# GpSimd takes eight of fifteen scan steps; lag kernels stored as shifted copies, Toeplitz matrix and residual rows read in long pieces

## The edit

GpSimd runs scan steps 1 to 8 of the own tokens, three, three and two of them ahead of its first three chain steps, and VectorE waits for a semaphore before it goes on with step 9. Ahead of its fourth chain step GpSimd writes the lag kernels to DRAM, 8 shifted copies of each of the four parts (32 DMAs; before, 4 DMAs from ScalarE's queue). The Toeplitz matrix is read in 8 DMAs of 16 rows of 16 KB (before, 16 DMAs of 512-byte pieces). The residual rows are appended to the input on the host and read in one DMA.

```diff
-    kb_dram = nc.dram_tensor("kb_dram", [NPAIR * 32, LAGS * HD], F32).ap()
+    kb_dram = nc.dram_tensor("kb_dram", [CH, HD, G * P], F32).ap()
...
-        for c0, n, o in ((C_OWN, OWN, 0), (C_OCTX, OCTX, OWN)):
-            sp.dma_start(view(xres, o, [[TOK, KT], [1, n]]), dview(A["x"], c0, [[KT * NTOK, P], [NEAR, KT], [1, n]])).then_inc(sem("xres_in"), 16)
+        sp.dma_start(view(xres, 0, [[1, KT * TOK]]), dview(A["x"], KT * NTOK, [[XROW, P], [1, KT * TOK]])).then_inc(sem("xres_in"), 16)
...
+        def lag_windows(n):
+
+            pool.wait_ge(sem("kb_evac"), n + 1)
+            for w in range(CH):
+                nc.gpsimd.dma_start(dview(kb_dram, w * HD * G * P + 8 * n * P, [[P, 8], [G * P, HD], [1, P]]),
+                                    kbp[n][:, w * HD:w * HD + P]).then_inc(sem("kb_out"), 16)
+
+        def scan(lo, hi):
...
+                TT(t3, li, cur(True), ALU.mult).then_inc(sem("pool_step"), 1)
+                n_pool[0] += 1
+                step(TT(h3, lr, cur(False), ALU.mult))
+                step(TT(t3, t3, nxt, ALU.add))
+                step(TT(nxt, h3, t3, ALU.add))
+
         pool.wait_ge(sem("chain_ready"), 1)
+        pool.wait_ge(sem("v_evac"), 8)
         for i in range(LINK):
+            if i == LINK - 1:
+                for n in range(4):
+                    lag_windows(n)
+            else:
+                scan(*((1, 4), (4, 7), (7, 9))[i])
+            if i == LINK - 2:
+                pool.sem_inc(sem("scan_passed"), 1)
...
-        pool.wait_ge(sem("kb_out"), 64)
+        pool.wait_ge(sem("kb_out"), 64 * CH)
         pool.wait_ge(sem("taps"), 2)
-        rk = LAGS * HD
         for s in range(CH):
-            for par in range(2):
-                nc.gpsimd.dma_start(view(toep, par * P, [[2 * P, NPAIR], [1, P]], 16 * s, 16),
-                                    dview(kb_dram, par * 16 * rk + (CH - 1 - s) * HD, [[rk, 16], [32 * rk, NPAIR], [1, P]])).then_inc(sem("toep_in"), 16)
+            nc.gpsimd.dma_start(view(toep, 0, [[1, G * P]], 16 * s, 16),
+                                dview(kb_dram, (CH - 1 - s) * HD * G * P, [[G * P, HD], [1, G * P]])).then_inc(sem("toep_in"), 16)
...
-            act.wait_ge(sem("kb_evac"), n + 1)
-            nc.scalar.dma_start(dview(kb_dram, n * P * LAGS * HD, [[LAGS * HD, P], [1, LAGS * HD]]), kbp[n][:, :]).then_inc(sem("kb_out"), 16)
...
             if i < 5:
                 output_weights(2 * i - 2)
             else:
-                scan(*((1, 4), (9, 11))[i - 5])
+                if i == 5:
+                    dve.wait_ge(sem("scan_passed"), 1)
+                scan(*((9, 11), (12, 13))[i - 5])
...
             if i == 5:
-                scan(4, 9)
+                scan(11, 12)
             if i == 6:
                 far_step(i - 2)
-                scan(11, BL)
+                scan(13, BL)
```

More of the change, by code:

```diff
@@ L38 @@
 NTOK = NEAR + FAR * P
+XROW = KT * (NTOK + TOK)
 GROUP_OF = (0, 0, 0, 0, 1, 2, 2)
@@ L332, in far_in @@
             n = KT * P
-            sp.dma_start(view(xf[i % 2], 0, [[1, n]]), dview(A["x"], KT * NEAR + i * n, [[KT * NTOK, P], [1, n]])).then_inc(sem(f"xf{i % 2}_in"), 16)
+            sp.dma_start(view(xf[i % 2], 0, [[1, n]]), dview(A["x"], KT * NEAR + i * n, [[XROW, P], [1, n]])).then_inc(sem(f"xf{i % 2}_in"), 16)
         def rows_in(g):
@@ L346, in _ @@
         sp.dma_start(kc[:, 0:K_LATE], dview(A["consts"], 0, [[NK, P], [1, K_LATE]])).then_inc(sem("consts_in"), 16)
-        sp.dma_start(view(xW, 0, [[1, KT * NEAR]]), dview(A["x"], 0, [[KT * NTOK, P], [1, KT * NEAR]])).then_inc(sem("xW_in"), 16)
+        sp.dma_start(view(xW, 0, [[1, KT * NEAR]]), dview(A["x"], 0, [[XROW, P], [1, KT * NEAR]])).then_inc(sem("xW_in"), 16)
         chunks(*range(AT_WIN + 1))
@@ L450, in _ @@
                                     dview(z_dram, 16 * g0 * CH * CHW + s * CHW, [[CH * CHW, 16], [16 * CH * CHW, ng], [1, CHW]])).then_inc(sem(f"u8{half}_in"), 16)
+        def lag_windows(n):
[4 more added lines that the diff above has]
+        def scan(lo, hi):
+            for j in range(lo, hi):
+                cur = lambda flip: view(st, (SR if flip else 0) + SPOS * j, [[-SR if flip else SR, 2], [SD + (BL - 2 * j) * SPOS, 2], [1, Q]])
+                nxt = view(st, SPOS * (j + 1), [[SR, 2], [SD + (BL - 2 * j - 2) * SPOS, 2], [1, Q]])
+                lr = view(lam8, 0, [[0, 2], [Q, 2], [1, Q]])
+                li = view(lam8, 2 * Q, [[2 * Q, 2], [Q, 2], [1, Q]])
+                h3, t3 = (view(kc, K_INV + 4 * Q * e, [[2 * Q, 2], [Q, 2], [1, Q]]) for e in range(2))
+                TT(t3, li, cur(True), ALU.mult).then_inc(sem("pool_step"), 1)
[3 more added lines that the diff above has]
+                step(TT(nxt, h3, t3, ALU.add))
         pool.wait_ge(sem("chain_ready"), 1)
+        pool.wait_ge(sem("v_evac"), 8)
         for i in range(LINK):
+            if i == LINK - 1:
[5 more added lines that the diff above has]
+                pool.sem_inc(sem("scan_passed"), 1)
             f = lambda flip: view(F, Q if flip else 0, [[2 * Q, 2], [-Q if flip else Q, 2], [1, Q]])
@@ L463, in _ @@
             pool.wait_ge(sem("f_added"), i + 1)
-        pool.wait_ge(sem("kb_out"), 64)
+        pool.wait_ge(sem("kb_out"), 64 * CH)
         pool.wait_ge(sem("taps"), 2)
-        rk = LAGS * HD
         for s in range(CH):
-            for par in range(2):
-                nc.gpsimd.dma_start(view(toep, par * P, [[2 * P, NPAIR], [1, P]], 16 * s, 16),
-                                    dview(kb_dram, par * 16 * rk + (CH - 1 - s) * HD, [[rk, 16], [32 * rk, NPAIR], [1, P]])).then_inc(sem("toep_in"), 16)
-        pool.wait_ge(sem("xres_in"), 32)
+            nc.gpsimd.dma_start(view(toep, 0, [[1, G * P]], 16 * s, 16),
+                                dview(kb_dram, (CH - 1 - s) * HD * G * P, [[G * P, HD], [1, G * P]])).then_inc(sem("toep_in"), 16)
+        pool.wait_ge(sem("xres_in"), 16)
         a = view(xres, 0, [[TOK, 4], [GRID_W, 2], [1, GRID_W]])
@@ L847, in _ @@
         weigh(FAR - 1)
-        pe.wait_ge(sem("toep_in"), 256)
+        pe.wait_ge(sem("toep_in"), 16 * CH)
         outputs_of_inputs(0)
@@ L1818, in core_tokens @@
     sets = [near] + [latents[j * OWN:(j + 1) * OWN][::way] for j in slot_blocks(core)]
+    sets.append(np.concatenate([latents[core * OWN:(core + 1) * OWN], context[core * OCTX:(core + 1) * OCTX]]))
     return np.ascontiguousarray(np.concatenate([x.reshape(-1, KT, P).transpose(2, 1, 0).reshape(P, -1) for x in sets], axis=1))
@@ L1867, in build_program @@
     nc = bass.Bass("TRN2", target_bir_lowering=False)
-    shapes = {"x": [P, KT * NTOK], "weights": [NCHUNK, P, CHUNK], "params": [P, NV], "bc": [P, 4, Q, HD], "consts": [P, NK], "rows": [3, P, 8 * P]}
+    shapes = {"x": [P, XROW], "weights": [NCHUNK, P, CHUNK], "params": [P, NV], "bc": [P, 4, Q, HD], "consts": [P, NK], "rows": [3, P, 8 * P]}
     ins = {name: nc.dram_tensor(f"in_{name}", s, F32, kind="ExternalInput").ap() for name, s in shapes.items()}
```

## What the kernel has to compute

```python
lam_bar = jnp.exp(lam * dt)
b_bar = ((lam_bar - 1.0) / lam)[..., None] * bmat
bu = jnp.einsum('blgh,gph->blgp', ug, b_bar)
h = _diag_scan(bu, lam_bar, h0, rev)          # h[t] = lam_bar * h[t-1] + bu[t], both directions
y = y + jnp.einsum('blgp,ghp->blgh', h, cmat).real.reshape(Bn, L, D_SSM)
```

## Where the time went without the edit

| what | before |
| --- | --- |
| time, median of 3 | 398.86 us |
| the profiled execution's own time | 400.12 us |
| its span (core 5, the slowest) | 398.6 us |
| spans of all cores | 392.3 to 398.6 us |
| PE, DVE, ACT, POOL busy | 88%, 55%, 30%, 15% |
| DVE busy, 128.5 to 169 us | 36.8 of 40.5 us |
| DMA busy share, 169 to 182 us / 197.5 to 211 us | 0.53 / 1.04, at 146 / 127 GB/s |
| 16 issues of toep by GpSimd, each 128 KB | 188.6 to 197.0 us, 562 ns each, 3.7 to 17.9 us to landing |

### Its profile

One profiled execution on the slowest core, in us unless ns is written; L12 is line 12 of the kernel. 1 busy time (PEld: TensorE's weight loads), 2 busy tenths in 40 slices (PEclk: granted clock), 3 DMA queues, 4 the chain that ended last, 5 costly groups with the idle time before them and its releaser, 6 DMA issues.

```text
span 398.6 us, 8825 instructions; the slowest of 8 cores (392.3 to 398.6 us)
## 1 busy us (share of the span) xinstructions
PE 349.6 (88%) x3332; PEld 271.7 (68%) x3332; DVE 220.8 (55%) x475; ACT 119.0 (30%) x285; POOL 61.4 (15%) x98
## 2 busy tenths in 40 slices
PE   0384899999997999999976777999999999999994
PEld 0220798865555444465434667899999999999993
DVE  2889999999979898995788641324000000000015
ACT  3330735565723344552050323222000000000024
POOL 2200058342010022031800200630000000000000
PEclk9995799999999999999998898999999999999999
DMA  7999997348827645746999992866778676774001
GB/s 181 320 333 319 342 321 245 89 103 214 246 80 221 205 141 178 265 113 204 111 112 261 283 336 86 288 247 248 275 255 292 247 289 247 298 243 180 2 0 59
DMA packets 17080, 84.47 MB, mean 212 GB/s; under 512 B 3216, under 2 KB 5520, under 8 KB 8336
## 3 DMA queue, kind: packets, MB, share of 16 engines
q1 hardware_dynamic: 14608, 80.28, 61.5%
q0 software_dynamic: 1280, 2.62, 5.7%
q10 hardware_dynamic: 1152, 1.02, 0.8%
HBM read 82.28 MB, written 1.64 MB: 211 GB/s over the span
## 4 chain that ended last, share of the span: by engine, by line
PE 74%; DVE 10%; DMA 7%; issue 4%; ACT 3%; POOL 1%; DVEq 1%; SPq 0%; ACTq 0%; POOLq 0%
PE banks L947 18%; PE banks L958 10%; PE banks L628 9%; DMA ring<-in_weights 4%; PE banks L932 4%; PE banks L586 4%; PE banks L864 4%; PE banks L598 4%; PE banks L511 3%; PE banks L649 3%; DMA xW<-in_x 3%; PE banks L530 2%; PE banks L563 1%; PE banks L887 1%; PE banks L744 1%
## 5 line engine op out<-in xcount | busy, mean ns | idle before, releaser
L947 PE MATMUL banks<-h,ring 128*128 128x144 f32 x576 | 72.0, 286 | 0.0
L947 PEld LDWEIGHTS banks<-h,ring 128*128 128x128 f32 x576 | 71.2, 190 | 0.0
L1703 DVE TENSOR_TENSOR fT<-gs,banks 128x144 f32<-128x144 f32 x18 | 5.5, 304 | 99.2 <-ACT gs L1274 99.2
L628 PE MATMUL banks<-ring,xf 128*128 128x512 f32 x112 | 49.6, 596 | 0.0
L958 PE MATMUL banks<-fT,ring 128*128 128x144 f32 x320 | 40.8, 286 | 0.0
L958 PEld LDWEIGHTS banks<-fT,ring 128*128 128x128 f32 x320 | 39.9, 190 | 0.0
L628 PEld LDWEIGHTS banks<-ring,xf 128*128 128x128 f32 x112 | 20.7, 190 | 23.4 <-issue 23.4
L1274 ACT ACTIVATE gs<-banks 128x144 f32<-128x144 f32 x18 | 5.2, 291 | 99.7 <-PE banks L947 99.7
L511 PE MATMUL banks<-ring,condT 128*2 128x512 f32 x192 | 25.5, 630 | 8.0 <-DMA ring<-in_weights 7.9
L530 PE MATMUL banks<-sq,ones_d 128*128 128x336 f32 x16 | 7.8, 652 | 16.0 <-ACT sq L1130 16.0
L586 PE MATMUL banks<-xW,ring 128*128 128x208 f32 x96 | 19.0, 349 | 0.2 <-ACT xW L1138 0.2
(11 more groups left out here) (258 smaller groups left out, 562.2 us busy)
## 6 DMA issues: line engine op xcount, KB each, us to landing
ring<-in_weights SPq DMA_DIRECT2D x67, 1024.0 KB, 7.3
xf<-in_x SPq DMA_DIRECT2D x7, 512.0 KB, 4.2
toep<-kb_dram POOLq DMA_DIRECT2D x16, 128.0 KB, 9.6
brow<-in_rows SPq DMA_DIRECT2D x3, 512.0 KB, 22.3
xW<-in_x SPq DMA_DIRECT2D x1, 1344.0 KB, 10.2
out_tokens<-res SPq DMA_DIRECT2D x2, 288.0 KB, 2.2
braw<-in_bc SPq DMA_DIRECT2D x1, 512.0 KB, 17.3
cc<-in_bc SPq DMA_DIRECT2D x1, 512.0 KB, 23.9
```

Of the source, the lines that this page charges most:

```text
L628: last = mm(B[i % 2][:, :], xf[i % 2][:, k, :], w_rows(k), start=(k == 0), stop=(k == KT - 1))
L947: last = mm(B[f % 4][:, TOK * e:TOK * e + TOK], w_tile(i, KT * e + k), h2[:, k, :], start=(k == 0), stop=(k == KT - 1))
```

## Forecast, written ahead of the run

The prediction took a loop between TensorE and VectorE to set the order of work from 183 to 227 us; 398.9 - 5.2 (earlier gathering) + 3.8 (late lag kernels) gave about 397.5 us, range 393 to 402.

## On the chip

Change in run time: +1.2%.

The changed kernel took 404.58 us (median of 4 runs, 403.17 to 405.37) beside 399.55 us for the kernel before (4 runs): a ratio of 1.0124, 95% interval 1.0098 to 1.0150, so some 5 us slower. The profiled execution took 404.78 us. In some executions, of kernels with and without the change, the cores of one die show a lower granted clock (about 0.9 instead of 0.96) and the time is some 12 to 23 us longer; ratios and intervals leave these out, and of the kernel whose rows lie 8 partitions apart, which had no other runs, only cores 4 to 7 at a clock of 0.97 are compared.

The account below looks back on a forecast made before the run.

Parts of the forecast that it names:

- the long reads should bring the matrix before it is wanted: At TensorE's last weighing: Toeplitz matrix present in time, removing a 2.71 us wait; last weighing ends near 210.8 us.
- a stretch with DMA room: Where GpSimd's 32 copies out were expected to fall; the forecast sum gave them no term.
- The way to a slower kernel: GpSimd's 32 copies, queued before its last chain step, bring the matrix some 5 us later, atop late lag kernels: about 404 us.
- The lag of VectorE: Between 129 and 166 us, beside 32 GpSimd operations: VectorE some 6 us behind, lag kernels about 3.8 us late.
- 1.9 us of slack: Between VectorE's last output weights (181.03 us) and the start of TensorE's lag kernels on them (182.90 us).
- The 5.2 us to be saved behind the scan: Last gathering starts near 212.2 us instead of 217.44, with eight scan steps off VectorE and the matrix in time.
- Behind 227 us everything moves along unchanged: After the TensorE and VectorE loop of 183 to 227 us, the rest of the kernel only shifts in time.

## Review

### Why the prediction was wrong

It forecast 397.5 us, within 393 to 402; the kernel took 404.58 beside 399.55. The main cause: the Toeplitz matrix comes in too late. GpSimd's 32 copies and its late-made lag kernels put the start of the reads back from 188.1 to 197.0 us (median of the cores). The reads themselves became only some 2 us shorter (25.7 to 23.5 us), as they are hardly faster than before where they have the queues alone (114 to 131 against 104 to 117 GB/s). So the matrix is used from 220.5 instead of 213.8 us on, and TensorE waits 8.6 us for it instead of 2.3. That a late start alone can do this is shown on the kernel before: with nothing changed but its reads held back by 10.1 us behind memsets, it took 409.42 us, 9.9 us more.

- **The failed step: "the long reads should bring the matrix before it is wanted" (before 210.8 us).** It came at 223.99 us on the slowest core. The step took it that short pieces made the reads slow; mostly they did not. Each read wrote 16 neighbouring partitions, in 512-byte pieces before and 16 KB rows after, and that is the limit: with the same rows written to partitions 8 apart the rate rose to 217 GB/s, and the slowest of cores 4 to 7 took 390.7 us instead of 400.4. With reads over all 128 partitions the kernel took 396.18 us, 0.8% under the kernel before. The Trainium skill's page "SBUF — State Buffer" (section "Door 1: The DMA port swizzle") states that 16 neighbouring partitions lie behind 4 of 16 ports and gives 104 GB/s for them; the traces are near it, with 104 to 117 GB/s before and 114 to 131 in the change. By the same section of the Trainium skill, partitions 8 apart lie behind 8 ports, for about 218 GB/s as an estimate from its figure per port; the trace has 217.
- **The start of the reads was left out of the sum.** The prediction put the 32 copies into "a stretch with DMA room" and gave them no time. What counts is their place: they stand ahead of the reads in GpSimd's order, 18.8 us of issuing from the first lag kernels on, and 5.0 us to the last landing. With the new store alone the reads started 4.8 us late, with the scan steps alone 2.6 us, with both 8.9.
- **The way to a slower kernel was named, its number came out by luck.** The prediction said that it would take about 404 us if the copies brought the matrix some 5 us later, on top of late lag kernels. The way is the measured one. But 404 lay outside its own range, the matrix came 6.7 us late by the medians of the cores (9.0 on the slowest), and the last lag kernels, 1.0 us late, are part of that and not on top.
- **The lag of VectorE was right in kind, too large in size.** Because GpSimd's scan steps run beside it, VectorE was foreseen 6 us late and the lag kernels 3.8 (6 less the 1.9 us of slack would be 4.1). It was taken as never idle in that stretch, but was busy for 36.8 of 40.5 us. The products beside GpSimd did lengthen (0.75 to 1.00 us), but the last output weights were made at 183.45 us instead of 181.03, and the last lag kernels began at 183.92 instead of 182.90. Another wait was not foreseen: VectorE's late input rows held ScalarE up, and TensorE waited 1.18 us for its lag kernels' eviction.
- **The 5.2 us to be saved behind the scan did not show.** VectorE's products for the last block were indeed ready sooner (214.99 against 217.19 us), and the gathering before the last one waits no more (1.53 us before); but TensorE then waits for the matrix, and the last gathering begins at 226.05 us instead of 217.44. With GpSimd's scan steps alone the kernel took 400.44 us beside 399.57, no gain, as its reads too started 2.6 us late. Where the matrix came in time, most of the saving is there: with the rows 8 partitions apart the last gathering of core 5 began at 213.64 us.
- **"Behind 227 us everything moves along unchanged" nearly held.** By the medians of the cores the first product with the states came 6.2 us later, and the span is 6.0 us longer.

What stays open: no run reads the long rows into 16 neighbours from the old start. The attempt, with half of the copies issued by ScalarE, blocked ScalarE and put the reads back to 202.5 us. So what an early start alone would have brought with these reads is not shown. Nor was the single read of the residual rows tried by itself; it was in every run built on the change.

### What to carry to other kernels

Before piece lengths are changed, read the rate that a transfer reaches alone and how many partitions each of its DMAs writes: here 16 neighbours gave 104 to 131 GB/s with pieces of 512 bytes and of 16 KB, and spreading the same bytes over all 128 partitions gave back 8.4 us. A DMA issue has a place in its engine's order: 32 issues of 0.6 us ahead of the reads put them back by 4.8 us with the scan steps left on VectorE, in a stretch where the DMA engines had room. When two parts of a change each cost under 1 us alone but 5 us together, look for one wait that both of them push.

### What the runs showed of the hardware that was not expected

Reads into 16 neighbouring partitions hold up the other queue as well. While they were under way beside weight chunks (q1), both together moved 133 GB/s with all engines busy; in the kernel whose rows lie 8 partitions apart the reads were done by then, and the chunks alone moved 363. With reads over 128 partitions, reads and chunks together moved 379 GB/s (core 4, 208 to 212 us). Windows of 212 to 216 us, the change (core 1), then the kernel with rows 8 apart (core 5):

```profile
DMA packets 65, 0.53 MB, mean 133 GB/s; under 512 B 16, under 2 KB 16, under 8 KB 16
...
q1 hardware_dynamic: 33, 0.27, 52.1%
q0 software_dynamic: 32, 0.26, 48.1%
```

```profile
DMA packets 264, 1.45 MB, mean 363 GB/s; under 512 B 31, under 2 KB 31, under 8 KB 158
...
q1 hardware_dynamic: 264, 1.45, 106.8%
```

The issue of a write with 8 x 16 separate places in DRAM took ScalarE about 590 ns, up to 3578, and blocked its other work for 14.3 us for twelve of them; the plain writes took 326 ns. Behind its wait of 11.17 us TensorE ran at the lower of its two clock levels, 1.2 GHz: the granted clock was 0.50 from 223 to 227 us, and the first sixteen products with the matrix took 1.08 us. In the kernel before, behind a wait of 2.71 us, the first sixteen took 0.64 us; the lower level came behind them (granted 0.50 from 216 to 219 us). Over 211 to 227 us the granted clock was 0.71, and 0.79 before.
